# Building the expert gates from two four-byte weight pieces instead of three two-byte ones

## The chip, the cores and the metric

The kernel runs on one core of a Trainium2 chip. Such a core has five engines that run beside each other and wait for each other on semaphores: TensorE (PE, the matrix products; its weight loads are listed apart as PEld), VectorE (DVE), ScalarE (ACT), GpSimd (POOL) and SyncE (SP, which here only issues transfers). The metric is the device time of one execution in microseconds (us), lower is better. Before the change the median of three runs is 1868.02 us (1868.01 to 1868.71).

## The reference, cut to what matters

The program is a two-layer encoder on 256 tokens of width 1024. Each layer has a mixer (attention, long convolutions, Fourier mixing) and then a retrieval of experts, and it is this second part that the change touches:

```
q = (xt @ w_query).reshape(T, 8, 2, 128)
s = einsum('thpd,phkd->thpk', q, sub_keys)          # 8 heads, 2 sides, 128 keys
s_top, i_top = top_k(s, 16)
best, pos = top_k(all 16 x 16 sums of the two sides, 16)
idx = i * 128 + j of the chosen pair                # one of 128 x 128 experts
g = softmax(best)
a = gelu(einsum('thkd,td->thk', u_tab[idx], x))
out = einsum('thk,thkd->td', g * a, v_tab[idx])
```

A token so has 8 x 16 = 128 picks, each with a key i, a key j and a softmax weight g. The kernel doesn't gather rows of the tables: it computes the product of all 16384 experts with all tokens, takes the GELU, and multiplies by a matrix of gates that holds g at the picked experts and 0 elsewhere.

## The kernel before, in words

All four-byte products must keep the accuracy of float32. The kernel gets there by pieces: every operand is a rounded upper piece (`tab_hi`, ACT's copy to float32r, a rounded four-byte type) and the rest (`tab_lo`, a subtraction on POOL or DVE), and TensorE adds three products of pieces. A layer has 296 tiles of weights, each loaded as 512 KB into one of the four slots of `raw`: the projections, then 128 tiles of the table u (tile j holds the experts whose second key is j), then 128 of the table v.

The u stage. `u_tile(i, s)` (lines 929 to 944) is 16 products: eight of 512 columns with `tab_hi` as the stationary operand (line 941), against upper and lower piece of the tokens at once, and eight of 256 columns with `tab_lo` (line 938). Two tiles make a pair: DVE adds the partial sums (`sum_pair`, line 1953), ACT takes the GELU (line 1341).

The gates. From tile 56 of u to tile 119 the gates are made beside the tiles: 64 groups of 4 tokens, one group for each tile, in `gates` (lines 952 to 964), two groups behind each second tile. For a token the gate matrix (128 keys i by 128 keys j) is a product over its 128 picks, which lie on the partitions: the stationary operand `columns` is 1 where the pick's key is i, the moving operand `rows` is the weight g where its key is j. DVE writes `rows` in `hot_rows` (line 2059, one instruction a token, two words of four bytes per column), and `columns` come from DVE in every second group (line 2066) and from ACT in the others (lines 1349 and 1357). Both have two slots, one for even and one for odd groups. The weight g is split into three bf16 pieces (lines 2048 to 2051), which lie as the two-byte halves of two four-byte words, `w_words`; the fourth half is set to zero once. So DVE writes two words a column, and TensorE reads three of the four halves: three bf16 products of 128 columns a token, 12 a group, 24 behind each second tile (line 962).

The order of the work is written out by hand, in hardware loops on each engine: an iteration is 4 tiles and 4 groups. Per pair of tiles DVE does eight `hot_rows`, `hot_columns`, `sum_pair`, two `weigh_group` (line 2073, which multiplies a gate bank from PSUM into `work`) and `gate_pair` (line 2081). TensorE's products of a group wait for its `rows` and `columns` and for the weighing that frees its PSUM bank; `hot_rows` wait for `gates_ready`, the products that free the slot.

Of the kernel before, what the change touches and what calls it, by code (L numbers as in the profile page):

```python
# [5 lines left out]
ALU = mybir.AluOpType  # L6
# [3 lines left out]
F32R = mybir.dt.float32r  # L10
BF16 = mybir.dt.bfloat16
U32 = mybir.dt.uint32

P = 128
DEPTH = 2
SEQ = 256
D = 1024
TB = SEQ // P
# [7 lines left out]
PH, KEYS, TOPK = 8, 128, 16  # L26
HP = 2 * PH
# [24 lines left out]


PE_, QE, PO, QO = range(4)


PARTS = ((0, 1), (0, 0), (1, 1))


FILTER_C, FILTER_M = 0, 1792  # L60
# [46 lines left out]
def at(signal, layer, count):  # L107

    return signal.sem, layer * signal.per_layer + count


def hybrid_encoder(nc, x_in, w_proj, sub_keys, tab_u, tab_v, pvec, pmat, gain_qk, kconst, cfilter,
                   cdft, final_g, out):
    with ExitStack() as ctx:
        def sb(name, shape, dt=F32):
            return ctx.enter_context(nc.sbuf_tensor(name, shape, dt))

        def sig(name, per_layer):
            return Signal(ctx.enter_context(nc.semaphore(name)), per_layer)
# [9 lines left out]
        w_lo = sb("w_lo", [P, 2, SEQ], F32R)  # L129
        picks = sb("picks", [P, 2, SEQ])  # L130
        w_words = sb("w_words", [P, SEQ, 2])
        onehot = sb("onehot", [P, 2, 10 * P])
        kc = sb("kc", [P, KC_N])
        pv = sb("pv", [P, PV_N])
        chosen = sb("chosen", [P, 3, TB, PICKS])
# [1 line left out]
        dist_abs = sb("dist_abs", [P, 4, P])  # L137
        sums = sb("sums", [P, 2, 2, SEQ])
        ps = ctx.enter_context(nc.psum_tensor("ps", [P, 8, 512], F32))

        x_hi, x_lo = x_hl[:, :, 0, :], x_hl[:, :, 1, :]
        workf = work[:, :, :].rearrange("p j t -> p (j t)")
        onef = onehot[:, :, :].rearrange("p s c -> p (s c)")
        w_halves = w_words[:, :, :].bitcast(BF16).rearrange("p t (k e) -> p t k e", e=2)
        rows = [onehot[:, s, 0:8 * P].rearrange("p (t k c) -> p t k c", t=4, k=2) for s in range(2)]
        row_halves = [onehot[:, s, 0:8 * P].bitcast(BF16).rearrange("p (t k c e) -> p t k c e", t=4, k=2, e=2)
                      for s in range(2)]
        columns = [onehot[:, s, 8 * P:10 * P].bitcast(BF16).rearrange("p (t c) -> p t c", t=4) for s in range(2)]
        picksf = picks[:, :, :].rearrange("p n t -> p (n t)")
        chosenf = chosen[:, :, :, :].rearrange("p n b t -> p (n b t)")  # L150

        def area(start, n):
            return workf[:, start:start + n]
# [84 lines left out]
        subk = area(SUBKEYS, HP * KEYS).rearrange("p (k n) -> p k n", k=HP)  # L238
        scores = area(SCORES, TB * HP * KEYS).rearrange("p (b k n) -> p b k n", b=TB, k=HP)
        cand = area(CAND, PH * TOPK * TOPK).rearrange("p (h a b) -> p h a b", h=PH, a=TOPK)  # L240
        v_top = onef[:, 0:512].rearrange("p (b k n) -> p b k n", b=TB, k=HP)
        i_top = onef[:, 512:1024].bitcast(U32).rearrange("p (b k n) -> p b k n", b=TB, k=HP)
        i_topf = onef[:, 1024:1536].rearrange("p (b k n) -> p b k n", b=TB, k=HP)
        best = onef[:, 1536:1792].rearrange("p (b h n) -> p b h n", b=TB, h=PH)
        pos = onef[:, 1792:2048].bitcast(U32).rearrange("p (b n) -> p b n", b=TB)
        minus_i = chosenf[:, 0:SEQ]
        iota_ps = ps[:, 7, 0:P]
        posf = onef[:, 1792:2048].bitcast(U32)
        place_u = onef[:, 0:512].bitcast(U32).rearrange("p (s n) -> p s n", s=2)

        v_first = ps[:, 7, 0:256].rearrange("p (m n) -> p m n", n=TOPK)
        place_f = ps[:, 6, :].rearrange("p (s n) -> p s n", s=2)
# [97 lines left out]
        picksT_done = sig("picksT_done", 1)  # L350
# [193 lines left out]
        def _(pe):  # L544
            mm, tr = nc.tensor.matmul, nc.tensor.transpose
            for l in range(DEPTH):
# [349 lines left out]
                for n in range(16):  # L896
                    part, k = n // 8, n % 8
# [3 lines left out]
                    for h in range(2):  # L901
                        in_halves(Q0 + n, h)
                        for c in range(4):
# [9 lines left out]
                            last = mm(bank, hi, x_lo[:, k, :], start=False, stop=(k == DT - 1), skip_group_check=True)  # L913
# [4 lines left out]
                for part, b in ((0, 0), (0, 1), (1, 0), (1, 1)):  # L918
# [4 lines left out]
                    for c in range(8 * part, 8 * part + 8):  # L923
                        last = mm(ps[:, 4 * b + c // 4, (c % 4) * P:(c % 4 + 1) * P],  # L924
                                  query_t[:, c, b * P:(b + 1) * P], subk[:, c, :], start=True, stop=True)
# [26 lines left out]
                def gates(i, s, first):  # L952

                    n = i * 4 + s - GATE0
                    pe.wait_ge(*at(hot_j, l, n + 1))
                    pe.wait_ge(*at((hot_i_act, hot_i_dve)[s % 2], l, i * 2 + s // 2 - GATE0 // 2 + 1))
                    if s >= 2 or not first:
                        pe.wait_ge(*at(weighted, l, n - 1))
                    for t in range(4):
                        gate = ps[:, 4 + s % 2, t * P:(t + 1) * P]  # L960
                        for n, (word, end) in enumerate(PARTS):
                            last = mm(gate, columns[s % 2][:, t, :], row_halves[s % 2][:, t, word, :, end],  # L962
                                      start=(n == 0), stop=(n == 2))
                    last.then_inc(gates_ready.sem, 1)

                def u_gates(i, first=False):
                    for s in range(4):
                        if s % 2 == 0:
                            pe.wait_ge(*(at(summed, l, i * 2 + s // 2 - 1) if first
                                         else at(gated, l, i * 2 + s // 2 - 1 - GATE0 // 2)))  # L970
                        u_tile(i, s, lo_pool, LO_G)
                        if s % 2:
                            gates(i, s - 1, first)
                            gates(i, s, first)
# [12 lines left out]
                for n in range(3):  # L987
                    for b in range(TB):
                        last = tr(ps[:, 4 + n // 2, (n % 2) * 256 + b * P:(n % 2) * 256 + (b + 1) * P],
                                  chosen[:, n, b, :], ident)  # L990
# [568 lines left out]
        def _(dve):  # L1559
            v = nc.vector  # L1560
            v.memset(small[:, 124:125], 0.0).then_inc(table_kept.sem, 1)
            v.memset(warm, 1.0).then_inc(warm_set.sem, 1)
            v.memset(w_halves[:, :, 1, 0], 0.0)
            count = [0]
            for l in range(DEPTH):

                def link(ins):

                    count[0] += 1
                    ins.then_inc(dve_step.sem, 1)  # L1570
                    dve.wait_ge(dve_step.sem, count[0])
# [472 lines left out]
                dve.wait_ge(*at(picksT_ready, l, 1))  # L2044
                v.tensor_copy(picks[:, 0:2, :], ps[:, 4, :].rearrange("p (n t) -> p n t", n=2))
                v.tensor_single_scalar(minus_i, ps[:, 4, 0:SEQ], -1.0, op=ALU.mult)
                rest = onef[:, 0:SEQ]
                link(v.tensor_copy(w_halves[:, :, 0, 1], ps[:, 5, 0:256]))
                link(v.tensor_tensor(rest, ps[:, 5, 0:256], w_halves[:, :, 0, 1], ALU.subtract))
                link(v.tensor_copy(w_halves[:, :, 0, 0], rest))  # L2050
                v.tensor_tensor(w_halves[:, :, 1, 1], rest, w_halves[:, :, 0, 0], ALU.subtract).then_inc(picksT_done.sem, 1)
                for s in (2, 3):
                    u_lower_early(EARLY // 4 + 1, s)
                settled(dve)
# [293 lines left out]
```

## Time and profile before

| | us |
|---|---|
| median of three runs | 1868.02 |
| the profiled execution | 1870.59 |
| its span | 1868.6 |
| TensorE busy in the span | 1846.2 |
| DVE busy | 1389.9 |
| ACT busy | 1166.3 |
| POOL busy | 740.9 |

The span is the part of the execution that the profile covers. The busy time of TensorE is that of its matrix products, whose records overlap: the mean duration of a record is longer than the step from one to the next. The chain of waits shows the step.

### The profile page before, as it was taken

How to read it: one execution, taken by the hardware profiler on the slowest of the kernel's cores; microseconds unless marked ns; L12 is line 12 of the kernel's file. 1: busy time of each engine (PE TensorE's matmuls, PEld its weight loads, DVE VectorE, ACT ScalarE, POOL GpSimd, SP SyncE). 2: the span in 40 equal slices, each digit the busy share in tenths (PEclk: the TensorE clock that was granted, in tenths of full speed). 3: DMA queues.
4: the chain of work that ended last, by engine and by line, in shares of the span. 5: the costliest groups of instructions: out<-in, count | busy, mean ns of one | idle time of the engine just before them, and what ended most of it. 6: DMA issues, size and time to landing. Idle time of an engine off the chain costs nothing.

```text
span 1868.6 us, 38942 instructions
## 1 busy us (share of the span) xinstructions
PE 1846.2 (99%) x11108; PEld 1593.6 (85%) x11108; DVE 1389.9 (74%) x3033; ACT 1166.3 (62%) x2295; POOL 740.9 (40%) x577
## 2 busy tenths in 40 slices
PE   8999999999999999999999999999999999999998
PEld 7889888888888888778888998888888888888886
DVE  7864998898897666676658569987888966666666
ACT  5654666777776555555566556667777665555554
POOL 5551988677760000010053439967777500000000
PEclk9999999999999999999999999999999999999999
DMA  6345555444445575555552545554444455555554
GB/s 225 91 137 157 189 186 190 163 150 146 147 156 180 191 244 200 188 182 182 190 157 68 169 154 186 184 192 156 148 149 148 141 192 195 191 191 192 193 194 150
DMA packets 90155, 319.75 MB, mean 171 GB/s; under 512 B 10310, under 2 KB 10728, under 8 KB 89832
## 3 DMA queue, kind: packets, MB, share of 16 engines
q1 hardware_dynamic: 90088, 318.92, 51.9%
q8 instruction: 34, 0.56, 0.1%
q14 instruction: 33, 0.27, 0.0%
HBM read 317.83 MB, written 1.05 MB: 171 GB/s over the span
## 4 chain that ended last, share of the span: by engine, by line
PE 94%; DVE 4%; ACT 1%; issue 1%; DMA 0%; POOL 0%; POOLq 0%; DVEq 0%; SPq 0%; ACTq 0%
PE ps L941 26%; PE ps L938 13%; PE ps L1015 12%; PE ps L1018 12%; PE ps L1017 12%; PE ps L962 5%; PE ps L908 2%; PE ps L910 2%; PE ps L913 2%; PE ps L924 1%; ACT work L1176 1%; PE ps L624 0%; PE ps L818 0%; PE ps L762 0%; PE ps L626 0%
## 5 line engine op out<-in xcount | busy, mean ns | idle before, releaser
L1527 POOL TENSOR_TENSOR tab_lo<-raw,tab_hi 128x512 fp32r<-128x512 f32 x448 | 574.6, 1296 | 255.9 <-ACT tab_hi L1302 172.8
L941 PE MATMUL ps<-x_hl,tab_hi 128*128 128x512 f32 x2048 | 660.9, 399 | 0.0
L2133 DVE TENSOR_TENSOR tab_lo<-raw,tab_hi 128x512 fp32r<-128x512 f32 x512 | 355.5, 695 | 256.5 <-ACT tab_hi L1414 255.0
L938 PEld LDWEIGHTS ps<-x_hl,tab_lo 128*128 128x128 f32 x2048 | 384.9, 188 | 87.8
L1302 ACT ACTIVATE tab_hi<-raw 128x512 fp32r<-128x512 f32 x504 | 313.5, 628 | 189.1 <-PE ps L941 188.1
L938 PE MATMUL ps<-x_hl,tab_lo 128*128 128x256 f32 x2048 | 403.3, 278 | 0.0
L1015 PE MATMUL ps<-tab_lo,w_hi 128*128 128x512 f32 x1024 | 399.3, 390 | 0.6 <-DVE w_lo L2173 0.6
L1017 PE MATMUL ps<-tab_hi,w_hi 128*128 128x512 f32 x1024 | 398.4, 389 | 0.0
L1018 PE MATMUL ps<-tab_hi,w_lo 128*128 128x512 f32 x1024 | 398.4, 389 | 0.0
L1414 ACT ACTIVATE tab_hi<-raw 128x512 fp32r<-128x512 f32 x512 | 319.8, 625 | 92.8 <-PE ps L1018 92.1
L941 PEld LDWEIGHTS ps<-x_hl,tab_hi 128*128 128x128 f32 x2048 | 317.7, 189 | 2.5 <-DVE tab_lo L2027 0.6
L2059 DVE SCALAR_TENSOR_TENSOR onehot<-ps,picks,w_words 128x256 f32<-128x256 f32 x512 | 206.6, 477 | 41.5 <-PE ps L962 41.1
L1404 ACT ACTIVATE w_hi<-work 128x256 fp32r (+1 forms) x256 | 107.0, 418 | 201.5 <-PE ps L1018 198.6
L1015 PEld LDWEIGHTS ps<-tab_lo,w_hi 128*128 128x128 f32 x1024 | 192.2, 188 | 42.6 <-DVE w_lo L2173 1.5
L1018 PEld LDWEIGHTS ps<-tab_hi,w_lo 128*128 128x128 f32 x1024 | 192.2, 188 | 39.9
L1017 PEld LDWEIGHTS ps<-tab_hi,w_hi 128*128 128x128 f32 x1024 | 192.3, 188 | 39.9
L1462 POOL TENSOR_TENSOR tab_lo<-raw,tab_hi 128x512 fp32r<-128x512 f32 (+1 forms) x84 | 106.7, 1296 | 172.6 <-ACT tab_hi L1061 167.2
L1555 POOL TENSOR_TENSOR small<-small 128x1 f32<-128x1 f32 x2 | 1.5, 770 | 378.5 <-DVE small L2216 378.5
L1061 ACT ACTIVATE tab_hi<-raw 128x512 fp32r<-128x512 f32 (+1 forms) x168 | 98.0, 609 | 79.9 <-PE ps L913 44.9
L1479 POOL TENSOR_TENSOR work<-work,kc 128x320 f32<-128x320 f32 x8 | 8.5, 1064 | 258.3 <-DVE w_lo L2173 258.3
L2173 DVE TENSOR_TENSOR w_lo<-work,w_hi 128x256 fp32r<-128x256 f32 x256 | 107.4, 419 | 0.0
L962 PE MATMUL ps<-onehot 128*128 128x128 bf16 x1536 | 99.7, 219 | 0.0
(231 smaller groups left out, 2342.6 us busy)
## 6 DMA issues: line engine op xcount, KB each, us to landing
raw<-tab_u SPq DMA_DIRECT2D x256, 512.0 KB, 3.2
raw<-tab_v SPq DMA_DIRECT2D x256, 512.0 KB, 3.2
raw<-w_proj SPq DMA_DIRECT2D x64, 512.0 KB, 3.7
raw<-w_proj SPq DMA_DIRECT2D x16, 384.0 KB, 3.2
work<-cdft SPq DMA_DIRECT2D x8, 256.0 KB, 3.7
work<-sub_keys SPq DMA_DIRECT2D x2, 1024.0 KB, 4.8
work<-pmat SPq DMA_DIRECT2D x4, 320.0 KB, 5.3
x<-x_in SPq DMA_DIRECT2D x2, 512.0 KB, 5.0
```

The source lines that it names most:

```text
L938: last = mm(ps[:, s, 0:256], half(tab_lo, s, h)[:, col], x_hi[:, 4 * h + k, :], start=False, stop=False, skip_group_check=True)
L941: last = mm(ps[:, s, :], half(tab_hi, s, h)[:, col], x_hl[:, 4 * h + k, :, :].rearrange("p a t -> p (a t)"), start=(h + k == 0), stop=(h + ...
L962: last = mm(gate, columns[s % 2][:, t, :], row_halves[s % 2][:, t, word, :, end], start=(n == 0), stop=(n == 2))
L1015: mm(bank, w_hi[:, s % 2, tok], lo, start=(first and s == 0), stop=False, skip_group_check=True)
L1017: mm(bank, w_hi[:, s % 2, tok], hi, start=False, stop=False, skip_group_check=True)
L1018: last = mm(bank, w_lo[:, s % 2, tok], hi, start=False, stop=last_tile, skip_group_check=True)
L1302: fn(half(tab_hi, s, h), half(raw, s, h), ACT.Copy).then_inc(hi_done.sem, 1)
L1414: fn(half(tab_hi, s, h), half(raw, s, h), ACT.Copy).then_inc(hi_done.sem, 1)
L1527: tt(half(tab_lo, s, h), half(raw, s, h), half(tab_hi, s, h).bitcast(F32), ALU.subtract).then_inc(lo_pool.sem, 1)
L2059: last = v.scalar_tensor_tensor(rows[slot][:, t, :, :], iota_ps.rearrange("p (e c) -> p e c", e=1).broadcast_to([P, 2, P]), picks[:, 1, ba ...
L2133: v.tensor_tensor(half(tab_lo, s, h), half(raw, s, h), half(tab_hi, s, h).bitcast(F32), ALU.subtract).then_inc(lo_dve.sem, 1)
L2173: v.tensor_tensor(w_lo[:, s % 2, :], work[:, i * 4 + s, :], w_hi[:, s % 2, :].bitcast(F32), ALU.subtract).then_inc(wlo_done.sem, 1)
```

## The change

The weight g is split into two pieces instead of three: a float32r piece and the rest (`w_words`, both of four bytes). `hot_rows` write both words as float32r into a new buffer `hot`, and a token's gates are two float32r products of 128 columns in place of three bf16 ones. The stationary operand `columns` becomes float32r too, since both operands have one type. Line numbers of the changed kernel are 3 lower in `gates` and 7 lower in `hot_rows`.

```diff
-PARTS = ((0, 1), (0, 0), (1, 1))
...
-        onehot = sb("onehot", [P, 2, 10 * P])
+        onehot = sb("onehot", [P, 12 * P])
+        hot = sb("hot", [P, 2, 12 * P], F32R)
...
-        rows = [onehot[:, s, 0:8 * P].rearrange("p (t k c) -> p t k c", t=4, k=2) for s in range(2)]
-        row_halves = [onehot[:, s, 0:8 * P].bitcast(BF16).rearrange("p (t k c e) -> p t k c e", t=4, k=2, e=2)
-                      for s in range(2)]
-        columns = [onehot[:, s, 8 * P:10 * P].bitcast(BF16).rearrange("p (t c) -> p t c", t=4) for s in range(2)]
+        w_upper = w_words[:, :, 0].bitcast(F32R)
+        rows = [hot[:, s, 0:8 * P].rearrange("p (t k c) -> p t k c", t=4, k=2) for s in range(2)]
+        columns = [hot[:, s, 8 * P:12 * P].rearrange("p (t c) -> p t c", t=4) for s in range(2)]
...
-                        for n, (word, end) in enumerate(PARTS):
-                            last = mm(gate, columns[s % 2][:, t, :], row_halves[s % 2][:, t, word, :, end],
-                                      start=(n == 0), stop=(n == 2))
+                        for word in range(2):
+                            last = mm(gate, columns[s % 2][:, t, :], rows[s % 2][:, t, word, :],
+                                      start=(word == 0), stop=(word == 1))
...
-            v.memset(w_halves[:, :, 1, 0], 0.0)
...
-                rest = onef[:, 0:SEQ]
-                link(v.tensor_copy(w_halves[:, :, 0, 1], ps[:, 5, 0:256]))
-                link(v.tensor_tensor(rest, ps[:, 5, 0:256], w_halves[:, :, 0, 1], ALU.subtract))
-                link(v.tensor_copy(w_halves[:, :, 0, 0], rest))
-                v.tensor_tensor(w_halves[:, :, 1, 1], rest, w_halves[:, :, 0, 0], ALU.subtract).then_inc(picksT_done.sem, 1)
+                link(v.tensor_copy(w_upper, ps[:, 5, 0:256]))
+                v.tensor_tensor(w_words[:, :, 1], ps[:, 5, 0:256], w_words[:, :, 0], ALU.subtract).then_inc(picksT_done.sem, 1)
```

The rest of the diff moves scratch of the retrieval (best values, indices and places of the picks) within `onehot`, which is now 1536 columns, and into `dist_abs`, which is unused at that time.

The first place is TensorE's queue in the loop over the gate groups: the end of the second tile of an iteration, the gate products behind it and the end of the loop's body. `tab_hi` and `tab_lo` are the pieces of the u tile, `onehot` and `hot` hold `rows` and `columns`. Before:

```order
L941 MATMUL ps<-x_hl,tab_hi 128x512 x2
L938 MATMUL ps<-x_hl,tab_lo 128x256 x2
L941 MATMUL ps<-x_hl,tab_hi 128x512
L962 MATMUL ps<-onehot 128x128 x24
L995 UNCONDITIONAL_BRANCH
```

and after the change:

```order
L938 MATMUL ps<-x_hl,tab_hi 128x512 x2
L935 MATMUL ps<-x_hl,tab_lo 128x256 x2
L938 MATMUL ps<-x_hl,tab_hi 128x512
L959 MATMUL ps<-hot 128x128 x16
L992 UNCONDITIONAL_BRANCH
```

In the same place stand 16 products in place of 24; the products around them are the same.

The second place is DVE's queue where the transposed picks come from PSUM and the weight is split, ahead of the first gate group. Before:

```order
L2045 COPY picks<-ps 128x512
L2046 TENSOR_SCALAR chosen<-ps 128x256
L2048 CAST w_words<-ps 128x256
L2049 TENSOR_TENSOR onehot<-ps,w_words 128x256
L2050 CAST w_words<-onehot 128x256
L2051 TENSOR_TENSOR w_words<-onehot,w_words 128x256
L2027 TENSOR_TENSOR tab_lo<-raw,tab_hi 128x512 x4
L1953 TENSOR_TENSOR sums<-ps,sums 128x512
L2059 SCALAR_TENSOR_TENSOR onehot<-ps,picks,w_words 128x256 x8
```

and after the change:

```order
L2041 COPY picks<-ps 128x512
L2042 TENSOR_SCALAR chosen<-ps 128x256
L2043 CAST w_words<-ps 128x256
L2044 TENSOR_TENSOR w_words<-ps,w_words 128x256
L2023 TENSOR_TENSOR tab_lo<-raw,tab_hi 128x512 x4
L1949 TENSOR_TENSOR sums<-ps,sums 128x512
L2052 SCALAR_TENSOR_TENSOR hot<-ps,picks,w_words 128x256 x8
```

Two of the four instructions that split the weight are gone, and nothing changed places: DVE still issues eight `hot_rows` of 256 elements a pair.

## Rows read from the trace of the kernel before

**Rows 1.** The page: busy time, slices of the span, and the chain by engine.

```profile
PE 1846.2 (99%) x11108; PEld 1593.6 (85%) x11108; DVE 1389.9 (74%) x3033; ACT 1166.3 (62%) x2295; POOL 740.9 (40%) x577
...
PEclk9999999999999999999999999999999999999999
...
PE 94%; DVE 4%; ACT 1%; issue 1%; DMA 0%; POOL 0%; POOLq 0%; DVEq 0%; SPq 0%; ACTq 0%
```

**Rows 2.** Windows over both gate stages: busy us (x instructions), granted clock, DMA.

```profile
343.86:565.40 221.54, 221.54 (x1770) 195.75 (x1770) 198.39 (x408) 165.29 (x344) 157.33 (x123) 1.00 0.45 149
1267.90:1490.60 222.70, 222.70 (x1762) 194.98 (x1762) 196.57 (x405) 163.23 (x343) 157.30 (x123) 1.00 0.45 148
```

**Rows 3.** The chain of waits over one pair: start us, us, what.

```profile
428.35 0.24 PE ps L941
428.58 1.40 PE ps L962 x24
429.99 0.29 PE ps L941
430.27 0.24 PE ps L938 x2
430.51 0.47 PE ps L941 x2
...
435.39 0.24 PE ps L941
435.63 1.40 PE ps L962 x24
```

**Rows 4.** The same chain where four-byte stationary operands meet 128 columns.

```profile
174.48 7.15 PE ps L924 x64
181.63 0.23 PE ps L941
...
79.00 1.75 PE ps L776 x16
...
1049.80 1.96 PE ps L607 x16
```

**Rows 5.** Durations by line, ns min/median/max: weight loads and products.

```profile
L962 PEld LDWEIGHTS ps<-onehot x1536: 95/96/101, 343.9 to 1490.1; 128*128 128x128 bf16 x192
L941 PEld LDWEIGHTS ps<-x_hl,tab_hi x2048: 186/188/192, 181.4 to 1512.6; 128*128 128x128 f32 x187
L938 PEld LDWEIGHTS ps<-x_hl,tab_lo x2048: 187/188/192, 181.5 to 1512.5; 128*128 128x128 f32 x187
L792 PEld LDWEIGHTS ps<-work x128: 132/137/137, 76.0 to 1018.0; 128*64 128x64 f32 x128
L924 PE MATMUL ps<-work x128: 273/275/275, 174.3 to 1105.4; 128*128 128x128 f32 x128
```

**Rows 6.** Weight loads in order of time: start us, us, count; products of one column.

```profile
88.37 0.97 PEld L802 LDWEIGHTS ps<-kc,work 128*128 128x128 f32 x8
```

**Rows 7.** The chain of waits in a stretch of 256-column products.

```profile
161.04 0.12 PE ps L913
161.16 0.12 PE ps L908
161.28 0.12 PE ps L910
```

**Rows 8.** DVE in order of time over a pair: start us, us, [idle before <-releaser].

```profile
429.78 3.23 DVE L2059 SCALAR_TENSOR_TENSOR onehot<-ps,picks,w_words 128x256 f32<-128x256 f32 x8 [0.65 <-PE ps L962]
432.93 0.68 DVE L2066 TENSOR_TENSOR onehot<-ps,picks 128x512 bf16<-128x512 f32 x1
433.52 0.68 DVE L1953 TENSOR_TENSOR sums<-ps,sums 128x512 f32<-128x512 f32 x1
434.12 1.28 DVE L2073 TENSOR_TENSOR work<-ps,work 128x512 f32 x2
435.63 0.69 DVE L2081 TENSOR_TENSOR work<-ps,work 128x512 f32 x1 [0.23 <-DVE work L2073]
436.68 3.23 DVE L2059 SCALAR_TENSOR_TENSOR onehot<-ps,picks,w_words 128x256 f32<-128x256 f32 x8 [0.36 <-PE ps L962]
```

**Rows 9.** Groups of instructions: same width, two- and four-byte output.

```profile
L1357 ACT ACTIVATE onehot<-dist_abs 128x512 bf16<-128x512 f32 x31 | 19.6, 631 | 1.0
L1302 ACT ACTIVATE tab_hi<-raw 128x512 fp32r<-128x512 f32 x127 | 79.8, 628 | 36.6 <-PE ps L941 36.4
L2027 DVE TENSOR_TENSOR tab_lo<-raw,tab_hi 128x512 fp32r<-128x512 f32 x4 | 2.5, 686 | 0.0
```

**Rows 10.** DVE where the weight is split, and the first wait behind it.

```profile
330.26 0.42 DVE L2049 TENSOR_TENSOR onehot<-ps,w_words 128x256 f32<-128x256 f32 x1
330.72 0.46 DVE L2050 CAST w_words<-onehot 128x256 bf16<-128x256 f32 x1
...
344.87 0.48 DVE L2059 SCALAR_TENSOR_TENSOR onehot<-ps,picks,w_words 128x256 f32<-128x256 f32 x1 [3.94 <-PE ps L962]
```

More of the change, by code:

```diff
@@ L142, in hybrid_encoder @@
         workf = work[:, :, :].rearrange("p j t -> p (j t)")
-        onef = onehot[:, :, :].rearrange("p s c -> p (s c)")
-        w_halves = w_words[:, :, :].bitcast(BF16).rearrange("p t (k e) -> p t k e", e=2)
-        rows = [onehot[:, s, 0:8 * P].rearrange("p (t k c) -> p t k c", t=4, k=2) for s in range(2)]
-        row_halves = [onehot[:, s, 0:8 * P].bitcast(BF16).rearrange("p (t k c e) -> p t k c e", t=4, k=2, e=2)
-                      for s in range(2)]
-        columns = [onehot[:, s, 8 * P:10 * P].bitcast(BF16).rearrange("p (t c) -> p t c", t=4) for s in range(2)]
+        onef = onehot[:, :]
+        distf = dist_abs[:, :, :].rearrange("p t c -> p (t c)")
+        w_upper = w_words[:, :, 0].bitcast(F32R)
+        rows = [hot[:, s, 0:8 * P].rearrange("p (t k c) -> p t k c", t=4, k=2) for s in range(2)]
+        columns = [hot[:, s, 8 * P:12 * P].rearrange("p (t c) -> p t c", t=4) for s in range(2)]
         picksf = picks[:, :, :].rearrange("p n t -> p (n t)")
@@ L240, in hybrid_encoder @@
         cand = area(CAND, PH * TOPK * TOPK).rearrange("p (h a b) -> p h a b", h=PH, a=TOPK)
[L241 to L245, printed above, removed]
+        v_top = distf.rearrange("p (b k n) -> p b k n", b=TB, k=HP)
+        i_top = onef[:, 0:512].bitcast(U32).rearrange("p (b k n) -> p b k n", b=TB, k=HP)
+        i_topf = onef[:, 512:1024].rearrange("p (b k n) -> p b k n", b=TB, k=HP)
+        best = onef[:, 1024:1280].rearrange("p (b h n) -> p b h n", b=TB, h=PH)
+        pos = onef[:, 1280:1536].bitcast(U32).rearrange("p (b n) -> p b n", b=TB)
         minus_i = chosenf[:, 0:SEQ]
         iota_ps = ps[:, 7, 0:P]
-        posf = onef[:, 1792:2048].bitcast(U32)
-        place_u = onef[:, 0:512].bitcast(U32).rearrange("p (s n) -> p s n", s=2)
+        posf = onef[:, 1280:1536].bitcast(U32)
+        place_u = distf.bitcast(U32).rearrange("p (s n) -> p s n", s=2)
         v_first = ps[:, 7, 0:256].rearrange("p (m n) -> p m n", n=TOPK)
```

## The prediction

> **What bounds the kernel now.** I read the page first. TensorE is busy 1846.2 of 1868.6 us, every slice of the span has the upper clock (2.4 GHz), and the chain that ended last lies on TensorE for 94% [rows 1]. So the reader should ask of each edit what it does to the step from one matrix product to the next, and of the other engines only whether they come late. Next I read the windows of the two gate stages: 221.54 and 222.70 us, TensorE busy in all of it, DVE in 198.39 and 196.57, ACT in about 165, POOL in 157 [rows 2]. DVE is the only engine near TensorE. Then the chain over one pair of tiles: the burst of gate products takes 1.40 us for 24, or 58 ns a product, and it comes again 7.05 us later (428.58, 435.63) with nothing but products between [rows 3]. There are 32 such pairs in each layer, 64 in all (1536 products of line 962 by 24 [rows 5]).
>
> One detail belongs to the burst: the first 512-column product behind it takes 0.29 us in the chain, where one behind other four-byte products takes 0.23 to 0.24 [rows 3, 4]. Its weight load can't hide under a product of 58 ns. I count these 0.06 us to the burst: 1.46 us a pair, 93 us over 64 pairs.
>
> **The price of the new products.** A pair now has 16 products in place of 24. They are single float32r products of 128 columns, and the trace has none of that shape. What would the step be? Three things could set it: the 128 columns, the load of the 128-column stationary operand, or a slower rate of the type at this width.
>
> By the columns alone it would be short. The 512-column products with four-byte operands step by 0.23 us and the 256-column ones by 0.12 [rows 3, 7]; a line through both (0.11 us for 256 columns) gives about 65 ns for 128.
>
> The loads say otherwise. A load of a four-byte operand lasts 188 ns, that of a bf16 operand of the same 128 columns 96 ns, and a four-byte one of 64 columns 137 ns [rows 5]. So 64 more four-byte columns cost 51 ns, and 128 of them some 100 to 110, on top of a fixed part that overlaps with the neighbours. The step between such loads is seen directly where nothing else can set it: the products of one single column. Eight loads take 0.97 us [rows 6]; with 0.19 for the last, the step is 0.78 / 7 = 0.111 us. This is what the bf16 products don't pay. Each product here has its own load, also where the stationary operand stays the same: 1536 loads for 1536 products before, though three in a row share `columns` [rows 5].
>
> The rows nearest to the new shape, a four-byte stationary operand against 128 columns, agree. In line 924, 64 products take 7.15 us, 112 ns each; the transposes of line 776 take 1.75 us for 16, those of line 607 1.96 us for 16 [rows 4]. 64 calls of line 924 left 128 records [rows 5], so a plain float32 product runs as two pieces, each with its load; a float32r product is one piece, as the 2048 records for 2048 calls of line 941 show. I take the step of line 924 for one piece: 16 x 0.112 = 1.79 us. The bounds for this mechanism are 1.75 and 1.96 us. Behind a run of 112 ns products the next 512-column one takes 0.23 us [rows 4], so the extra 0.06 of the bf16 burst is gone.
>
> The Trainium skill says this too, in its page "TensorE: Matmul & The Clock Gate" (Weight-path perf modes): fast weight load is on when the operand has 128 columns and isn't FP32; the 96 against 188 ns of this trace agree. Its section "LDWEIGHTS" gives columns / 1.2 ns, so 107 ns for 128 columns: an estimate by that page is 16 x 0.107 = 1.71 us a burst.
>
> **The sum.** Per pair 1.79 - 1.46 = +0.33 us, if TensorE stays the bound; 64 x 0.33 = +21 us. By the bounds: 1.75 gives +0.29 and +19 us, 1.96 gives +0.50 and +32 us. The turning point is 1.46 / 16 = 91 ns a product: below it the change gains, above it it costs.
>
> **The other parts.** All lie beside TensorE's work.
> - `hot_rows` still write 256 four-byte elements an instruction, eight a pair in 3.23 us [rows 8]. Only the type of the output changes; on DVE a 512-element operation with float32r output takes 686 ns and `hot_columns` to bf16 680 (0.68 us) [rows 8, 9]; ACT's one-hot to bf16 takes 631 and its copy to float32r 628 [rows 9]. I count nothing.
> - The split of the weight loses two DVE instructions, 0.42 + 0.46 us a layer, and DVE waits 3.94 us for TensorE shortly after [rows 10]. Nothing on the path. The memset at the start goes too, once, beside the first loads.
> - Does DVE become late? With the longer burst the first group's products end 8 x 0.112 = 0.90 us after the burst's start, in place of 0.70, so `hot_rows` start at most 0.2 us later, while TensorE returns for the next gates 0.33 us later. DVE now waits 0.36 or 0.65 us a pair ahead of `hot_rows` [rows 8]; its share only falls. In the second layer the same pairs take 222.70 - 221.54 = 1.2 us longer [rows 2]; at most this much could be hidden, and I leave it out.
> - The moved scratch keeps the same instructions with the same shapes; no cost.
>
> The sum stands against the profiled execution: span 1868.6 + 21 = 1889.7, its own time 1870.6 + 21 = 1891.7. That execution is 2.6 us above the median of the runs, 1868.0, so for the median I say 1868.0 + 21.1 = 1889 us.
>
> **The rivals.**
>
> *The columns set the step, and the change gains.* If loads of float32r operands hide under the neighbouring products whatever their width, the step is 65 ns and the burst 16 x 0.065 = 1.04 us, plus 0.06 for the product behind: 1.10, or -0.36 us a pair, -23 us. DVE then takes a part back: from the start of `hot_rows` at 429.78 to the end of the last piece at 436.32 it has 6.54 us of work in a pair [rows 8], and with the 0.23 us that it waits for its own last weighing or so at each turn it can't turn faster than about 6.75, where TensorE would need 7.05 - 0.36 = 6.69. So -0.30 a pair, -19 us: 1849 us. For it speaks that the 256-column products step by 0.12, hardly more than their columns. Against it speaks the step of the one-column products, 111 ns, which have nothing but a load, and that 0.12 is just above 0.111: a product of 256 columns is the narrowest that would hide such a load. From 91 ns a product downward this rival decides the sign. The same page of the Trainium skill (Back-to-back issue gap) has a sustained figure of 81 ns a product at 128 columns, without a type. An estimate by it is 16 x 0.081 = 1.30 us, -0.16 a pair, so 1858 us; the bf16 step of 58 ns in this trace is already below that figure, so it doesn't describe this stream well.
>
> *The narrow float32r product runs at the rate of plain float32.* A plain float32 product of 128 columns takes two pieces, 2 x 112 = 223 ns [rows 4, 5]. If the rounded type keeps its single rate only from some width on, which the trace can't exclude since its narrowest float32r product has 256 columns, the burst is 16 x 0.223 = 3.57 us, +2.11 a pair, +135 us: 2003 us. For it speaks nothing in the trace; against it that one call is one piece at 256 and at 512 columns alike (2048 records for lines 938 and 941 each [rows 5]).
>
> *The change doesn't shorten the list.* 16 products stand where 24 stood, so this is excluded.
>
> **How the numbers follow.** Loads set the step: 0.80, time 1889, own range 1882 to 1904 (the bounds give 1887 and 1900; I add some us on both sides for hand-overs and for a step that differs a little from line 924's). Plain float32 rate: 0.10, 2003 us. Columns set it: 0.09, 1846 to 1862 us. No change within 0.2%, about what a measurement of this kernel can tell from none: 0.01, since it would need a step of 88 to 95 ns just at the turning point. So faster 0.09, same 0.01, slower 0.90. The range is the first case's own; it leaves out 0.2.
>
> **What the profile after would show.** The burst in the chain: 1.75 to 1.96 us for 16 products, near 1.79, and 0.23 for the product behind it. Weight loads in the gates: 188 ns in place of 96. The period of a pair 7.38 us, and the gate stages near 232 us each. DVE's busy time there the same, its waits for the gate products longer. A period below 7.05 makes the sign wrong, a burst of more than 3 us makes the size wrong; a burst as forecast with a longer period would mean that DVE or ACT has become late, and the wait ahead of the first gate product would name it.

## The result and the profile after

The changed kernel takes 1886.32 us (median) against 1868.01, ratio 1.0096 with a 95% interval of 1.0083 to 1.0110: 18.3 us slower. The forecast was 1889, range 1882 to 1904. One of the four executions of the changed kernel took 6622.49 us, for a reason that nothing here shows; the other three lie between 1886.07 and 1886.45, and the ratio goes by them.

First the page of the changed kernel, as in [rows 1]: busy us and count by engine, then the chain by engine.

```profile
PE 1863.3 (99%) x10596; PEld 1619.8 (86%) x10596; DVE 1384.2 (73%) x3028; ACT 1170.8 (62%) x2295; POOL 743.4 (39%) x577
...
PE 94%; DVE 4%; ACT 2%; issue 1%; POOL 0%; DMA 0%; POOLq 0%; DVEq 0%; SPq 0%; ACTq 0%
```

512 products fewer (11108 to 10596) and 17 us more busy time. TensorE is still the bound. The chain of waits over one pair of the changed kernel (start us, us, what) answers to [rows 3]:

```profile
423.41 0.23 PE ps L938
423.64 1.73 PE ps L959 x16
425.37 0.29 PE ps L938
425.66 0.23 PE ps L935 x2
...
431.00 1.74 PE ps L959 x16
```

The burst takes 1.735 us for 16 products where it took 1.40 for 24. It comes again after 7.36 us against 7.05. The mean over the burst is 108 ns, but this is not the step: the first gate product comes out only 0.06 us behind the 512-column one, and the other 15 follow in 1.67 us, 112 ns each, against 58 before. The same chain from the second product on:

```profile
423.70 1.67 PE ps L959 x15
```

The durations of the new products and their loads (ns min/median/max), to be laid beside [rows 5]:

```profile
L959 PEld LDWEIGHTS ps<-hot x1024: 187/192/192, 342.3 to 1506.2; 128*128 128x128 f32 x171
L959 PE MATMUL ps<-hot x1024: 222/274/277, 342.5 to 1506.2; 128*128 128x128 f32 x171
```

1024 records for 64 x 16 calls: a float32r product of 128 columns is one piece. Its load is 192 ns long against 96. The product's record is 274 ns long and the step 112: durations overlap, the price is in the step. DVE, against [rows 8], does the same work in the same time and waits longer ahead of its rows (0.89 us where it was 0.36, and at the turn of DVE's loop 0.75 where it was 0.65):

```profile
424.82 3.23 DVE L2052 SCALAR_TENSOR_TENSOR hot<-ps,picks,w_words 128x256 fp32r<-128x256 f32 x8 [0.89 <-PE ps L959]
427.97 0.68 DVE L2059 TENSOR_TENSOR hot<-ps,picks 128x512 fp32r<-128x512 f32 x1
...
432.12 3.23 DVE L2052 SCALAR_TENSOR_TENSOR hot<-ps,picks,w_words 128x256 fp32r<-128x256 f32 x8 [0.75 <-PE ps L959]
```

Where do the 18 us lie? The first and last burst of each layer in the chain give it: 32 bursts, so 31 steps from the start of the first to that of the last. Before:

```profile
344.02 1.40 PE ps L962 x24
562.47 1.40 PE ps L962 x24
1268.03 1.40 PE ps L962 x24
1488.99 1.40 PE ps L962 x24
```

After:

```profile
342.64 1.74 PE ps L959 x16
570.91 1.73 PE ps L959 x16
1276.49 1.74 PE ps L959 x16
1504.75 1.73 PE ps L959 x16
```

Layer 1: 218.45 to 228.27, +9.8 us or 0.317 a pair. Layer 2: 220.96 to 228.26, +7.3 us or 0.235 a pair. Together 17.1 us. From the last burst of layer 1 to the first of layer 2 both kernels take the same (705.56 and 705.58 us), although this stretch begins with a burst that is 0.33 us longer. From the last burst of layer 2 to the end of the span it is 379.6 and 379.8 us. The two spans differ by less, 15.9 us, because the kernel before reached its first burst 1.4 us later (344.02 against 342.64); the last experiment below comes back to that. Layer 2 lost less because the kernel before had 2.5 us of waiting there, which the new one hasn't.

### The profile page after: what moved, and what is told of

Its sections match the earlier page's. It is cut to its first block, busy times and chain, and to the rows that moved or that the text cites. A ratio compares the mean times of both kernels' runs of the same rounds, so it can differ in the third digit from the quotient of the medians.

```text
span 1884.5 us, 37913 instructions
## 1 busy us (share of the span) xinstructions
PE 1863.3 (99%) x10596; PEld 1619.8 (86%) x10596; DVE 1384.2 (73%) x3028; ACT 1170.8 (62%) x2295; POOL 743.4 (39%) x577
## 4 chain that ended last, share of the span: by engine, by line
PE 94%; DVE 4%; ACT 2%; issue 1%; POOL 0%; DMA 0%; POOLq 0%; DVEq 0%; SPq 0%; ACTq 0%
PE ps L938 25%; PE ps L935 13%; PE ps L1012 12%; PE ps L1014 12%; PE ps L1015 12%; PE ps L959 6%; PE ps L907 2%; PE ps L905 2%; PE ps L910 2%; ACT work L1173 1%; PE ps L921 1%; PE ps L621 0%; PE ps L815 0%; PE ps L759 0%; PE ps L623 0%
## 5 line engine op out<-in xcount | busy, mean ns | idle before, releaser
L2052 DVE SCALAR_TENSOR_TENSOR hot<-ps,picks,w_words 128x256 fp32r<-128x256 f32 x512 | 206.6, 476 | 57.7 <-PE ps L959 57.5
L1552 POOL TENSOR_TENSOR small<-small 128x1 f32<-128x1 f32 x2 | 1.5, 769 | 379.6 <-DVE small L2209 379.6
L959 PEld LDWEIGHTS ps<-hot 128*128 128x128 f32 x1024 | 124.3, 192 | 2.8
L959 PE MATMUL ps<-hot 128*128 128x128 f32 x1024 | 121.4, 271 | 0.0
```

The source lines that it names most:

```text
L959: last = mm(gate, columns[s % 2][:, t, :], rows[s % 2][:, t, word, :], start=(word == 0), stop=(word == 1))
L2052: last = v.scalar_tensor_tensor(rows[slot][:, t, :, :], iota_ps.rearrange("p (e c) -> p e c", e=1).broadcast_to([P, 2, P]), picks[:, 1, ba ...
```

## The experiments

**What sets the 112 ns?** Three kernels keep the changed kernel's 16 products a pair and change one operand's width.

```diff
-  last = mm(gate, columns[s % 2][:, t, :], rows[s % 2][:, t, word, :], ...)
+  last = mm(gate[:, 0:64], columns[s % 2][:, t, :], rows[s % 2][:, t, word, 0:64], ...)
```

> The changed kernel with the same 16 gate products a pair, but each moves only the first 64 of its 128 columns (gates of keys j from 64 on are left out). If the load of the 128-column stationary operand sets the step, nothing changes: 108 ns a product, 1.73 us a burst, time 1886 us. If a float32r product of this width moved its columns at half rate (128 columns at two cycles are 107 ns too), 64 columns would take 53 ns or so, the burst would fall to about 0.9 us, and the time to where DVE stops it, 1860 to 1870 us.

Measured: 1886.6 us, ratio to before 1.0098 (1.0069 to 1.0128). Half the moving columns, the same time:

```profile
429.85 1.71 PE ps L959 x16
```

And from the second product of this burst on:

```profile
429.88 1.67 PE ps L959 x15
```

112 ns a product, as with 128 columns. The columns don't set the step.

```diff
+  last = mm(gate[0:64, :], columns[s % 2][:, t, 0:64], rows[s % 2][:, t, word, :], ...)
```

> The changed kernel with only the first 64 of the 128 columns of the stationary operand (keys i from 64 on are left out); the 128 moving columns stay. Load theory: a load of 64 four-byte columns costs half, some 55 ns, so the 128 moving columns (about 65 ns) set the step, the burst falls from 1.73 to about 1.05 us; TensorE alone would then need 6.70 us a pair, but DVE turns at about 7.05 to 7.15, so the time falls only to 1864 to 1872 us. Half-rate theory: step and burst as they are, 1886 us.

Measured: 1862.36 us, ratio 0.9967 (0.9954 to 0.9981). Its load, and its burst and the product behind it in order of time:

```profile
L959 PEld LDWEIGHTS ps<-hot x1024: 132/135/139, 341.0 to 1481.6; 128*64 128x64 f32 x171
```

```profile
423.80 1.12 PE L959 MATMUL ps<-hot 128*64 128x128 f32 x16
424.95 0.49 PE L938 MATMUL ps<-x_hl,tab_hi 128*128 128x512 f32 x1
```

The bursts that lie in the chain take 0.96 us, 60 ns a product:

```profile
341.37 0.96 PE ps L959 x16
```

With half the load the same 128 columns take little more than the 58 ns of bf16. So the narrow float32r product is not slow by its type, and the load alone made it slow. (Whether its columns or the halved load set the 60 ns, this run doesn't tell.)

```diff
+  wide = ps[:, 4 + s % 2, (t % 2) * 256:(t % 2) * 256 + 256]
+  last = mm(wide, columns[s % 2][:, t, :], rows[s % 2][:, t, :, :].rearrange("p k c -> p (k c)"), ...)
```

> The changed kernel with 16 gate products a pair that each move 256 columns (both words at once, into a gate bank in which tokens overwrite each other: the gates are wrong). Load theory: 256 columns just hide the load, the step goes from 108 to about 120 ns, the burst to 1.9 us, the time to about 1886 + 64 x 0.17 = 1897 us: twice the columns for a ninth more time. A cost by columns would give a burst of 3.5 us and about 2000 us.

Measured: 1896.84 us, ratio 1.0153 (1.0124 to 1.0183).

```profile
434.46 1.90 PE ps L960 x16
436.36 0.23 PE ps L938
```

119 ns a product. From 64 to 128 to 256 moving columns the step goes 112, 112, 119 ns: flat until the columns outlast the load. Here the product behind the burst takes 0.23 us, the step that it has elsewhere.

**Can the load hide elsewhere?** DVE is relieved first, so that TensorE alone decides; then the gate products are spread between 512- and 256-column ones.

```diff
-  v.scalar_tensor_tensor(rows[slot][:, t, :, :], iota ... broadcast_to([P, 2, P]), ...)
+  v.scalar_tensor_tensor(rows[slot][:, t, 0:1, :], iota ... broadcast_to([P, 1, P]), ...)
...
+  last = mm(gate, columns[s % 2][:, t, :], rows[s % 2][:, t, 0, :], ...)
```

> The changed kernel with DVE relieved: it writes only the upper word, 128 elements a token, and both products of a token read it (the lower piece of the weight is left out, the upper counted twice). TensorE has exactly the products of the change. If TensorE alone sets the changed kernel's time: 1886 us, bursts of 1.73 us. If DVE shares in the 18 us: some us less.

Measured: 1885.82 us, ratio 1.0095 (1.0078 to 1.0111). DVE has no share in the loss.

```diff
 # r2: second half of the pair's second u tile
   for k, low in order:
       last = mm(... the u product ...)
+      g, t = steps.pop(0)        # groups s - 1, then s; tokens 0 to 3
+      if t == 0: gate_waits(i, g, first)
+      gate_token(g, t)           # its two products
```

> As r1_short_rows, but the 16 gate products don't stand in a row: two of them follow each of the 8 products of the second half of the pair's second tile. Theory one: a load can run only beside the one product ahead of it, so each gate product still costs its full load, 108 ns, wherever it stands: 1886 us, as r1_short_rows. Theory two: loads run further ahead, and hide under the 512-column products: a gate product costs its columns, some 65 ns, 0.6 us less a pair, 1845 to 1860 us.

Measured: 1886.15 us, ratio 1.0099 (1.0082 to 1.0116), the same as r1. In the chain the products only share the time out differently:

```profile
421.66 0.17 PE ps L965 x2
421.83 0.17 PE ps L935
422.00 0.17 PE ps L965 x2
...
422.34 0.17 PE ps L965 x2
422.52 0.28 PE ps L938
```

Two gate products and a 256-column one together take 0.34 us where the latter alone took 0.117: 0.22 for two. This alone settles nothing, since three loads of 0.112 in a row need 0.34 by either theory. With a 512-column one it is 0.45 against 0.233: 0.22 again, where loads that run further ahead would have left about 0.35 (0.23 and two times 0.06). Four of the eight places in a pair are of this kind, so theory two stood for 0.4 us a pair, or 26 us in all; none of it is there. The loads show why:

```profile
422.75 0.19 PEld L938 LDWEIGHTS ps<-x_hl,tab_hi 128*128 128x128 f32 x1
422.86 0.42 PEld L965 LDWEIGHTS ps<-hot 128*128 128x128 f32 x2
```

A load lasts 0.19 us, so the second of the two gate loads starts 0.23 us after the first, where loads in a row start 0.11 us apart: beside the 512-column product only the first gets in. So a gate product costs a load, 0.11 us, also next to products long enough to hide two. This is what one expects if only the next product's load runs beside the current one. The Trainium skill ("TensorE: Matmul & The Clock Gate", section "Architectural detail") says that the queue can pull weight loads ahead of products in flight; this trace shows it for one load (a 512-column product steps by 0.23 us with the next load inside this time), and no gain from more.

**What would fewer bf16 products have given?** The kernel before with two of its three pieces.

```diff
-PARTS = ((0, 1), (0, 0), (1, 1))
+PARTS = ((0, 1), (0, 0))
```

> The kernel before with two bf16 products a token in place of three (the third piece of the weight is left out), so 16 bf16 products a pair against the 16 float32r products of the change; DVE's rows are as wide as before. Load theory: 58 ns each, burst 0.93 us. TensorE alone would need 6.58 us a pair and save 30 us; but I expect DVE to turn no faster than about 7.05 to 7.15 us a pair, so the time is 1864 to 1872 us. If DVE had the room that its waits in the profile suggest (0.36 to 0.65 us a pair ahead of its rows), it would be 1840 to 1850 us.

Measured: 1864.47 us, ratio 0.9979 (0.9968 to 0.9991). The burst is 0.94 us for 16, the same count as the change in little over half its time, but the kernel gains only 3.6 us of 30. DVE now stops the pair, and TensorE shows a wait for its last piece, `gate_pair` (engine, line, [idle before <-releaser]):

```profile
424.90 1.09 PE L962 MATMUL ps<-onehot 128*128 128x128 bf16 x16
426.05 0.49 PE L941 MATMUL ps<-x_hl,tab_hi 128*128 128x512 f32 x1
...
431.74 1.20 PE L962 MATMUL ps<-onehot 128*128 128x128 bf16 x16
433.24 0.50 PE L941 MATMUL ps<-x_hl,tab_hi 128*128 128x512 f32 x1 [0.29 <-DVE work L2081]
```

DVE in the same kernel:

```profile
426.55 3.23 DVE L2059 SCALAR_TENSOR_TENSOR onehot<-ps,picks,w_words 128x256 f32<-128x256 f32 x8 [0.65 <-PE ps L962]
...
433.37 3.23 DVE L2059 SCALAR_TENSOR_TENSOR onehot<-ps,picks,w_words 128x256 f32<-128x256 f32 x8 [0.27 <-DVE work L2081]
...
440.55 1.66 DVE L2059 SCALAR_TENSOR_TENSOR onehot<-ps,picks,w_words 128x256 f32<-128x256 f32 x4 [0.65 <-PE ps L962]
```

14.00 us for two pairs (6.82 and 7.18), where it was 14.09 (6.90 and 7.19) with TensorE as the bound. The "0.65 <-PE" stands there although the whole burst was over at 425.99, 0.56 us before DVE's rows start: it is no wait for TensorE. The chain of this kernel lies on DVE and names what fills the time from DVE's last piece to its rows, steps of DVE's own instruction queue (DVEq) and issue:

```profile
425.21 0.70 DVE work L2081
425.94 0.04 DVEq L2112
426.02 0.06 DVEq L2112
426.07 0.14 issue
...
426.32 0.10 DVEq L2059
```

**Does relieving DVE free the gain?** Both bf16 pieces lie in one four-byte word, so DVE can write 128 elements a token.

```diff
 # e5 and:
-  v.scalar_tensor_tensor(rows[slot][:, t, :, :], iota ... broadcast_to([P, 2, P]), ...)
+  v.scalar_tensor_tensor(rows[slot][:, t, 0:1, :], iota ... broadcast_to([P, 1, P]), ...)
```

> The kernel before with two bf16 pieces of the weight, both in one four-byte word: two products a token (the third piece is left out) and DVE writes 128 elements a token in place of 256. TensorE's pair is 5.59 + 0.93 + 0.06 = 6.58 us and DVE has 1 us less work or more, so TensorE is the bound again: 64 x -0.47 = -30 us, about 1838 us. If the gain stays away (1865 or more) something other than DVE's work stops the pair.

Measured: 1834.95 us, ratio 0.9825 (0.9808 to 0.9841), 33 us below the kernel before.

```profile
341.66 0.94 PE ps L962 x16
348.24 0.94 PE ps L962 x16
```

The pair is 6.58 us (341.66 to 348.24), as TensorE's rows gave it.

```diff
 # the changed kernel with
-  for word in range(2): last = mm(gate, columns, rows[..., word, :], ...)
+  last = mm(gate, columns[s % 2][:, t, :], rows[s % 2][:, t, 0, :], start=True, stop=True)
 # and DVE's rows of 128 elements as in r1
```

> The changed kernel with the rounded upper piece alone: 8 float32r products a pair and 128 elements a token from DVE (the rest of the weight is left out). 8 x 0.108 = 0.87 us a burst against 0.94 for the 16 bf16 products of e6_bf16_two_short_rows: TensorE's pair is 6.5 us, so 1831 us, about 4 us below that kernel.

Measured: 1828.99 us, ratio 0.9792 (0.9778 to 0.9805): the fastest of the study. The burst is 0.84 us for 8 products, 0.06 for the first and 112 ns for each of the others. It keeps one rounded piece of the weight, e6 two bf16 ones, the change both four-byte ones, so these are other points of accuracy, not the same kernel faster.

**The 2.5 us of the second layer.** The kernel before with DVE relieved and TensorE's 24 products kept.

```diff
-PARTS = ((0, 1), (0, 0), (1, 1))
+PARTS = ((0, 1), (0, 0), (0, 0))
 # and DVE's rows of 128 elements
```

> The kernel before with DVE relieved: 128 elements a token, and three bf16 products a token of which the third reads the second piece again (the third piece is left out). TensorE's work is that of the kernel before, 7.05 us a pair. If the 2.5 us that the second layer's gate stage takes longer are TensorE waiting for DVE's last piece of a pair, they go: both layers 218.4 us from first to last burst, time 1868.0 - 2.5 = 1865.5 us. If they have another cause, the layer keeps 220.9 us and the time 1868 us.

Measured: 1865.39 us against 1868.34 beside it, ratio 0.9985 (0.9976 to 0.9994).

```profile
342.19 1.40 PE ps L962 x24
560.63 1.40 PE ps L962 x24
1265.29 1.40 PE ps L962 x24
1483.74 1.40 PE ps L962 x24
```

Both layers 218.4 us: the wait is gone, and it was for DVE. Why DVE comes late in layer 2 alone stays open. In the kernel before, `gate_pair` ends 0.15 us ahead of the product that it holds back:

```profile
1318.00 0.69 DVE L2081 TENSOR_TENSOR work<-ps,work 128x512 f32 x1 [0.22 <-DVE work L2073]
...
1318.84 0.50 PE L941 MATMUL ps<-x_hl,tab_hi 128*128 128x512 f32 x1
```

Both kernels once more, for what differs outside the gates:

> The kernel before, profiled a second time, for the two places outside the gate bursts where the first pair of profiles differs: at 15.7 to 19 us TensorE's granted clock was at its lower level before and not after (1.5 us), and in the second layer each other pair took 0.2 us longer before (2.5 us in all). If either belongs to the kernel it is there again: layer 2 from first to last burst 220.9 us against 218.5 in layer 1. If it is chance it may be gone.

> The changed kernel, profiled a second time. If its longer burst hides the hand-over that the kernel before waits for in the second layer, both layers again take 228.3 us from first to last burst, and the time is 1886 us. The low clock near 16 us may appear here too, if it is chance.

Measured: 1867.58 and 1885.37 us, 17.8 apart. The layers took 218.44 and 220.91 us before, 228.26 and 228.27 after: both are the kernels' own. From burst to burst that is 17.2 us; the rest of the 17.8 lies mainly ahead of the first burst (341.73 and 342.27 us). The low clock at the start isn't the kernel's own, since its second profile doesn't have it. TensorE's granted clock from 15.6 to 19 us (third number from the right) in the first profile of before and in the second:

```profile
15.60:19.00 3.40, 3.40 (x13) 3.40 (x12) 1.63 (x5) 1.55 (x4) 1.74 (x2) 0.52 0.87 274
```

```profile
15.60:19.00 3.40, 3.40 (x21) 3.40 (x20) 2.49 (x7) 2.70 (x7) 2.37 (x3) 1.00 1.00 331
```

## Why the prediction was right, point by point

- *TensorE bounds the kernel, so the step of its products decides.* Right: r1 takes a third of DVE's row writing away (3.23 to 2.16 us a pair) and leaves the time (1885.8 against 1886.3).
- *The load of the four-byte stationary operand sets the step.* Right, and shown from both sides: e1 halves the moving columns and changes nothing, e2 halves the load and the step falls from 112 to 60 ns, e3 doubles the columns for 7 ns. The 112 ns taken from line 924 is the step that the new products have.
- *The burst takes 1.79 us and the 0.06 us behind it go away.* The sum is right, its two parts are not. Forecast were 1.79 and 0.23 us, measured 1.735 and 0.285: 2.02 us both times. The chain counts from the end of one product to the end of the next. The first gate product ends 0.06 us behind the 512-column one, 0.05 less than the step, and the 512-column product behind the burst takes 0.05 more than its own. With half the columns (e1) both go further: 0.03 for the first, 1.67 for the other 15, 0.31 behind, again 2.01. With 256 columns (e3), where the load is hidden, it is 0.11 and 0.23. So the 0.06 behind a burst is a matter of where short products end, and to leave it out of the new kernel while all 16 products were priced at a full load came to the right total. Behind line 924, of the plain float32 type, it is 0.23, and no run varies what makes this difference. The pair came out 0.32 us longer, forecast 0.33.
- *At most 1.2 us hidden in the second layer, left out.* Too small: 2.5 us. The windows of [rows 2] ended shortly after each layer's last burst, at different distances, and showed only half of it. From burst to burst it is 220.96 - 218.45. This is the term that brings the forecast of +21 down to +18: 64 x 0.317 = 20.3, less 2.5 is 17.8.
- *The split of the weight, the types and the moved scratch cost nothing.* Nothing speaks against it: between the gate stages of the two layers the profiles agree within 0.1 us. Ahead of the first burst they can't tell to better than half a microsecond.
- *The rival by columns (1849 us).* Its mechanism is refuted by e1, and its price was wrong as well. I let DVE turn in 6.75 us, because I took its 0.36 to 0.65 us ahead of `hot_rows` for waits on TensorE that would shrink, and added 0.23 us that the 6.54 already held. e5 and e2 give TensorE the room, the two waits only fall to 0.27 and 0.65, and DVE turns in 6.54 + 0.27 and 6.54 + 0.65, 7.0 in the mean: even had the step been 60 ns, the change would have come out near e2's 1862 us.
- *The rival at the plain float32 rate (2003 us).* Refuted by e2's 60 ns and by one record a product.

## What to carry to other kernels

Price a narrow product by the longer of two numbers, its moving columns and the load of its stationary operand, and take the load from a row with the same operand type: here a step of 58 ns for bf16 against 112 for float32r (whether the type or the four bytes make the load long, these runs don't separate), so 24 bf16 products beat 16 float32r ones. Where an engine waits "for" another by the profile, see whether the wait shrinks when that one gets faster before counting it as room; two engines that turn in 7.0 and 7.05 us must both be shortened, which took e5's 3.6 us to e6's 33. And don't divide a short burst by its count: read the step inside it, since the first piece and the one behind it belong together.

## What the runs showed of the hardware beyond that

- A float32r product of 128 columns is one piece and steps by 60 ns where its load is halved (e2), close to the 58 of bf16; the narrowest in the kernel before had 256.
- Loads of a four-byte 128-column operand in a row step by 112 ns (after, e1, e7), though each record is 192 ns long. A 512-column product hides one of them and not a second (r2 against r1, 1886.15 and 1885.82 us).
- Within one kernel the clock early in the run can differ from execution to execution: 0.52 of full speed (near the 1.2 GHz level) over 3.4 us in one profile of the kernel before and 1.00 in the other. Ahead of it TensorE had been busy 3.11 of 5 us in the one and 4.34 in the other.
